# The order of the seven products, the x rows' buffers and the planner's prices in an eight-core encoder step

## The chip, the cores and the metric

The kernel runs on the 8 cores of one Trainium2 chip. Each core computes one of the eight prompt streams and two of the sixteen sample streams, with the same program and no talk between cores. The metric is the device time of the slowest core in microseconds. The engines are called as the profile calls them: PE (matmuls), PEld (PE's weight loads), DVE (vector), ACT (scalar), POOL (GpSimd), SP (the queue that issues most DMAs).

## The reference, cut to what matters

One encoder layer is applied to 8192 rows of 1024 values per prompt stream (and to 64 sample rows per core):

```python
z = x @ w_in                                   # u | v | B | C | x_in
v = layernorm_per_head(v); a = u * (mask(w_s) @ v + b_s)
cx = gc * xin; conv = causal width-3 over cx; b = gb * conv
x = layernorm(ALPHA * x + concat(a, b) @ w_out)
q = x @ w_q; p = softmax(q @ mem_k / 16)
x = layernorm(ALPHA * x + (p @ mem_v) @ w_mem_o)
x = layernorm(ALPHA * x + (silu(x @ w_gate) * (x @ w_up)) @ w_down)
```

## The kernel before, in words

**Tiles.** A core goes through 16 tiles of 512 rows. A tile has an M part and an F part. The M part is `front` (L1031: x rows in, transposed to `xT`, the v projection, four rounds m of conv and gating groups, the output projection, layernorm 0) and `attention` (L1173: scores, softmax, output projection, layernorm 1). The F part is the feed-forward: `ffn_plain` for the first three tiles, `ffn` (L1218) for the other thirteen. The M part of tile t+1 runs on PE in between the products of the F part of tile t. I call the place where `attention` of one tile ends and `front` of the next begins a junction; there the feed-forward of the tile before is in its down part.

**Seven products.** `ffn` multiplies 2x2 blocks with seven products instead of eight. `ORDER7` (L22) gives their order, 1, 2, 6, 7, 5, 3, 4, in the up part (L1240, for six groups p of hidden columns) and in the down part (L1315). Products 1, 6, 5 and 3 add up in one PSUM bank per matrix ("bank 1"), 7 and 4 in another ("bank 7"), 2 has its own. In the up part the bank's state is copied to SBUF by ACT (L1265) after products 1, 6 and 5 and added to another bank by DVE (L1270) after products 2, 5 and 4; after product 3 bank 1 is read as it is. `quarter` (L1205) then applies tanh (ACT, L1210), one DVE step (L1211) and the product into `hT` (POOL at L1215, or DVE where the operands are in PSUM). In the down part `resid` (L1302) adds a bank to the residual rows `xres` on DVE (L1307 the first time, L1310 after that); after product 5 both bank 1 and bank 7 are added.

**x rows.** `front` gets each 128-row part of x twice: as 32 bits into `xres` by SP, and converted to 16 bits by a DMA that POOL issues (L1037) into one of the two `x16` buffers, from which PE transposes it (`tr8`, L638 to L651; PE at L647, ACT's copy at L650). The same two buffers take in turn the 16-bit output of every layernorm tail (`ln_tail`, L955; ACT's copy at L976), so that there are twelve uses of two buffers in a tile: four x parts, four tails of layernorm 0, four of layernorm 1.

**The layernorm tail** of one part: DVE adds the projection (L993) and takes statistics (L952, L961, L962), POOL raises to the power -1/2 (L964), DVE applies mean and gain (L967) and scale and bias (L970), ACT converts (L976), PE transposes (L647), ACT copies out (L650).

**Order.** Nothing is ordered by hand. Each operation is recorded with a key (its place in the tile's PE work, L467; lower goes first) and a price in us, and `Sched.plan` (L121) simulates the engines once, while the program is built, with these prices and with fixed latencies between operations (L234). What it finds is the fixed order of each engine's queue; on the chip a queue runs in that order and waits where the plan was wrong. DMA issues stand in the queues of SP or POOL in the same way. `LEAD` (L1459) says by what part of a tile the M part's keys run ahead of the F part's.

Of the kernel before, what the change touches and what calls it, by code (L numbers as in the profile page):

```python
# [21 lines left out]
ORDER7 = (1, 2, 6, 7, 5, 3, 4)  # L22
# [52 lines left out]
class Sched:  # L75
# [55 lines left out]
    def plan(self):  # L131
# [58 lines left out]
        while left:  # L190
# [139 lines left out]
def c_pool(n):  # L330
    return 0.2 + 0.00225 * n
# [6 lines left out]
def build(NT):  # L338
# [54 lines left out]
    with contextlib.ExitStack() as st:  # L393
# [11 lines left out]
        NX16 = 2  # L405
# [11 lines left out]
        Pb = [T("Pb%d" % i, [128, 512], BF16) for i in range(2)]  # L417
# [222 lines left out]
        def tr8(src, sbuf_, SP, idt, ib, dst, dbufs, kind, dt):  # L640
# [8 lines left out]
            op("tensor", f, nb * 0.06, reads=[sbuf_, ib], writes=[L])  # L649
# [305 lines left out]
        def ln_tail(li, c, s):  # L955
# [55 lines left out]
        def softmax(L, SP, mask, dst, db):  # L1011
# [8 lines left out]
                                    for h in range(2)][-1], 2 * (c_act(256, 1) + 0.2), reads=[L, bm], writes=[bp, bd])  # L1020
            op("vector", lambda e: e.reciprocal(out=X6[0:SP, 4:6], in_=X6[0:SP, 2:4]), 0.1, reads=[bd], writes=[bd])
            if mask is not None:
                op("vector", lambda e: e.tensor_tensor(out=X6[0:SP, 4:6], in0=X6[0:SP, 4:6], in1=bmask[:, mask, :], op=ALU.mult),
                   0.1, reads=[bd, buf("bmask")], writes=[bd])
            op("scalar", lambda e: [e.activation(out=P[0:SP, h * 256:(h + 1) * 256], in_=P[0:SP, h * 256:(h + 1) * 256],
                                                 func=AF.Copy, scale=X6[0:SP, 4 + h:5 + h])
                                    for h in range(2)][-1], 2 * c_act(256, 1), reads=[bp, bd], writes=[bp])
# [3 lines left out]
        def front(c):  # L1031
# [16 lines left out]
            for s in subs:  # L1048
                L = lease("M")
                for j in range(2):  # L1050
                    def f(e, L=L, s=s, j=j):
                        for k in range(4):
# [8 lines left out]
                   4 * c_dve(128, True), reads=[L], writes=[b6])  # L1061
# [3 lines left out]
                   0.1, reads=[b4], writes=[bv])  # L1065
# [3 lines left out]
                                                                            op0=ALU.mult, op1=ALU.mult), 0.1, reads=[b4, br], writes=[bn])  # L1069
# [34 lines left out]
            for m in range(4):  # L1104
# [98 lines left out]
        sgc = [0]  # L1203

        def quarter(Cg, bg, Cu, bu_, psum, w, dst, hb):  # L1205
# [5 lines left out]
            op("vector", lambda e: e.scalar_tensor_tensor(out=g, in0=g, scalar=1.0, in1=Cg(), op0=ALU.add, op1=ALU.mult), c_dve(w, psum),  # L1211
# [6 lines left out]
        def ffn(c):  # L1218
# [5 lines left out]
            for o_, a_, c_, rd, wr in ((T1, B12, B11, h12 + h11, bT1), (T2, B22, T1, h22 + bT1, bT2), (B12, B22, B12, h22 + h12, h12),  # L1224
                                       (T4, B21, T2, bT2 + h21, bT4)):
                op("vector", lambda e, o_=o_, a_=a_, c_=c_: e.tensor_tensor(out=o_, in0=a_, in1=c_, op=ALU.subtract), c_dve(1024),
                   reads=rd, writes=wr)
            rhs = {1: (B11, h11), 2: (B21, h21), 6: (T2, bT2), 7: (B12, h12), 5: (T1, bT1), 3: (B22, h22), 4: (T4, bT4)}
            for p in range(6):
# [5 lines left out]
                for i in ORDER7:  # L1235
# [4 lines left out]
                    else:  # L1240
                        ks, ms = 256, 128
                        if i in (7, 3):
                            base = 1024
                        else:
                            nq = 2 if i in (6, 5) else 1
                            base = 0
                            ft, bf = fload(wscS[q:q + nq].rearrange("q p n -> p q n"), ["WG5_%d" % (q + z) for z in range(nq)])
                    R, rb = rhs[i]
                    for mat in range(2):
# [312 lines left out]
```

How the kernel before makes its waits and increments, by code:

```python
                def body(eng, ops=ops, e=e):  # L295
                    waited = {}
                    dwaited = {}
                    for o in ops:
                        best, dmadeps = o.deps
                        for pe_, d in best.items():
                            if waited.get(pe_, 0) < d.sig:
                                eng.wait_ge(sems[pe_], d.sig)
                                waited[pe_] = d.sig
                        for s, c in dmadeps.items():
                            if dwaited.get(s, 0) < c:
                                eng.wait_ge(dsems[s], c)
                                dwaited[s] = c
                        inst = o.fn(eng)
                        if o.dma:
                            inst.then_inc(dsems[o.stream], 16)
                        elif o.signal:
                            inst.then_inc(sems[e], 1)
                    if e == final_wait_eng:
                        for s, c in self.stream_cnt.items():
                            if dwaited.get(s, 0) < c:
                                eng.wait_ge(dsems[s], c)
```

## Time and profile before

| | us |
|---|---|
| median of 3 runs (lowest, highest) | 3566.37 (3562.93, 3567.62) |
| the profiled execution: its time | 3567.88 |
| its span on the slowest core, core 3 | 3566.0 |
| spans of the eight cores | 3530.2 to 3566.0 |
| PE busy on core 3 | 3238.7 (91%) |
| DVE, ACT, POOL busy | 2394.4, 1463.8, 1047.6 |
| start of the first x load of the junctions, tiles 6 and 7 | 1421.76 and 1618.29 |

A time is 1.9 us above its span. PE is the busiest engine by far, and its queue is in order, so the question at each place is which wait ended last before PE went on. The profile's granted clock of PE (PEclk) is a share of full speed: 1.00 is 2.4 GHz and 0.50 is 1.2 GHz; a value between is a mean over a stretch with both.

### The profile page before, as it was taken

What the parts mean: (1) busy time and instruction counts of PE and PEld (TensorE: products, weight loads), DVE (VectorE), ACT (ScalarE), POOL (GpSimd) and SP (SyncE); (2) the same over time, 40 slices, a digit from 0 to 9 for tenths busy, and PEclk for the clock granted to TensorE, in tenths of its full rate; (3) what the DMA queues carried; (4) which work ended last, traced back from release to release, by engine and by line L of the source; (5) the groups of instructions that cost most, each with busy time, mean ns of one, the idle gap of its engine ahead of it and who ended that gap; (6) DMA issues with size and microseconds to landing.
All of it is one profiled execution on the core that took longest, in us unless ns stands there. A gap on an engine that the chain in (4) does not pass through costs nothing.

```text
span 3566.0 us, 67199 instructions; the slowest of 8 cores (3530.2 to 3566.0 us)
## 1 busy us (share of the span) xinstructions
PE 3238.7 (91%) x20754; PEld 1909.2 (54%) x20754; DVE 2394.4 (67%) x4470; ACT 1463.8 (41%) x2718; POOL 1047.6 (29%) x914
## 2 busy tenths in 40 slices
PE   3667999998999999999999998999999898999986
PEld 2333444443446565565747465665647475655654
DVE  1636566677658677677777676677777776776764
ACT  2446353232333435353534434353535344353532
POOL 1100002213024242424334242424333242424243
PEclk8779999999999999999999999999999999999998
DMA  7785788877657686867777686867777686868675
GB/s 206 221 266 172 223 266 251 278 249 227 213 160 251 201 283 225 258 222 230 242 215 267 212 293 193 269 226 240 237 220 253 215 277 200 279 224 254 211 241 200
DMA packets 313737, 835.33 MB, mean 234 GB/s; under 512 B 27295, under 2 KB 104607, under 8 KB 313390
## 3 DMA queue, kind: packets, MB, share of 16 engines
q1 hardware_dynamic: 304094, 814.12, 70.2%
q0 software_dynamic: 9296, 16.91, 3.3%
q8 instruction: 177, 2.90, 0.3%
q14 instruction: 170, 1.39, 0.1%
HBM read 765.64 MB, written 82.19 MB: 238 GB/s over the span
## 4 chain that ended last, share of the span: by engine, by line
PE 68%; DVE 9%; DMA 8%; issue 6%; POOL 5%; SPq 2%; ACT 2%; DVEq 0%; POOLq 0%; ACTq 0%
PE bank L1259 20%; PE bank L1098 11%; PE bank L1003 9%; PE bank L1329 8%; PE bank L1185 5%; DMA x<-x_prompt 5%; PE bank L1404 4%; POOL small L964 4%; PE bank L1053 3%; DVE xres L970 2%; PE bank L647 2%; PE bank L1437 2%; DVE xres L993 2%; DVE small L952 2%; SPq L591 1%
## 5 line engine op out<-in xcount | busy, mean ns | idle before, releaser
L1098 PE MATMUL bank<-xT,mring 128*128 128x512 bf16 x2048 | 514.5, 382 | 9.2 <-DVE mixT L1142 8.8
L964 POOL TENSOR_TENSOR small<-small 128x1 f32<-128x1 f32 (+1 forms) x195 | 229.1, 1182 | 994.1 <-DVE small L962 875.2
L1003 PE MATMUL bank<-mring,mixT 128*128 128x512 bf16 x2048 | 510.3, 381 | 4.6 <-DVE cx L1117 3.5
L1215 POOL TENSOR_TENSOR hT<-snap,sg 128x512 f16<-128x512 f32 (+1 forms) x234 | 281.5, 1203 | 672.8 <-DVE sg L1211 613.7
L1270 DVE TENSOR_TENSOR snap<-bank,snap 128x512 f32<-128x512 f32 (+1 forms) x468 | 292.9, 640 | 127.4 <-ACT snap L1265 89.2
L1265 ACT ACTIVATE snap<-bank 128x512 f32<-128x512 f32 (+1 forms) x468 | 255.4, 557 | 298.0 <-PE bank L1259 289.3
L1259 PE MATMUL bank<-x2T,fring 128*128 128x256 f16 x2560 | 328.8, 273 | 7.0 <-DVE tb L1137 5.9
L1098 PEld LDWEIGHTS bank<-xT,mring 128*128 128x128 bf16 x2048 | 199.9, 98 | 197.9 <-issue 15.7
L1003 PEld LDWEIGHTS bank<-mring,mixT 128*128 128x128 bf16 x2048 | 200.5, 98 | 196.3 <-issue 11.0
L976 ACT ACTIVATE x<-xres 128x1024 bf16<-128x1024 f32 (+1 forms) x128 | 135.3, 1057 | 403.6 <-DVE xres L970 346.8
L993 DVE SCALAR_TENSOR_TENSOR xres<-xres,bank 128x512 f32<-128x512 f32 x280 | 191.2, 683 | 155.0 <-PE bank L1003 144.7
L952 DVE BATCH_NORM_STATS2 small<-xres 128x6 f32<-128x512 f32 x384 | 266.4, 694 | 36.1 <-DVE xres L993 0.5
L1259 PEld LDWEIGHTS bank<-x2T,fring 128*128 128x128 f16 x2560 | 247.8, 98 | 71.5 <-issue 7.8
L1210 ACT ACTIVATE sg<-snap 128x512 f32<-128x512 f32 (+1 forms) x234 | 138.0, 590 | 323.4 <-DVE snap L1270 312.1
L1185 PE MATMUL bank<-mring,xT 128*128 128x512 bf16 x1024 | 256.2, 384 | 7.7 <-ACT xT L650 4.6
L1259 PE MATMUL bank<-x2T,stg 128*128 128x256 f16 x2016 | 258.4, 274 | 3.1 <-DMA stg<-wscG 3.1
L1259 PE MATMUL bank<-Tb,fring 128*128 128x256 f16 x2032 | 258.2, 273 | 1.0 <-issue 0.4
L1329 PE MATMUL bank<-fring,hT 128*128 128x512 f16 x974 | 236.3, 379 | 1.2 <-DMA fring<-wscD 0.8
L1259 PEld LDWEIGHTS bank<-Tb,fring 128*128 128x128 f16 x2032 | 197.6, 98 | 57.9 <-issue 4.5
L1259 PEld LDWEIGHTS bank<-x2T,stg 128*128 128x128 f16 x2016 | 195.7, 98 | 53.5 <-issue 3.4
L970 DVE SCALAR_TENSOR_TENSOR xres<-xres,small,lnb 128x1024 f32<-128x1024 f32 x128 | 172.0, 1344 | 58.2 <-POOL small L964 58.0
L650 ACT ACTIVATE xT<-bank 128x1024 bf16<-128x1024 bf16 x128 | 130.1, 1023 | 192.6 <-PE bank L647 192.5
(207 smaller groups left out, 5282.1 us busy)
## 6 DMA issues: line engine op xcount, KB each, us to landing
mring<-wscM SPq DMA_DIRECT2D x338, 512.0 KB, 5.8
fring<-wscG SPq DMA_DIRECT2D x288, 512.0 KB, 5.9
stg<-wscG SPq DMA_DIRECT2D x215, 512.0 KB, 6.1
fring<-wscD SPq DMA_DIRECT2D x116, 512.0 KB, 5.0
stg<-wscD SPq DMA_DIRECT2D x89, 512.0 KB, 5.3
xres<-x_prompt SPq DMA_DIRECT2D x64, 512.0 KB, 8.9
y_prompt<-xres SPq DMA_DIRECT2D x64, 512.0 KB, 7.8
fring<-wscD SPq DMA_DIRECT2D x56, 384.0 KB, 4.4
```

The lines of the kernel that those rows point to most:

```text
L952: op("vector", lambda e: e.bn_stats(out=stl[li][0:c.SP, i, n * 6:(n + 1) * 6], in_=c.xr[0:c.SP, s, n * 512:(n + 1) * 512]), c_dve(512), re ...
L964: op("gpsimd", lambda e: e.tensor_tensor(out=m[0:SP, i, 3:4], in0=m[0:SP, i, 2:3], in1=mhalf[0:SP, 0:1], op=ALU.pow), 0.6, reads=[br, buf( ...
L970: op("vector", lambda e: e.scalar_tensor_tensor(out=xv, in0=xv, scalar=m[0:SP, i, 3:4], in1=lnb[li][0:SP, :], op0=ALU.mult, op1=ALU.add), ...
L993: op("vector", lambda e: e.scalar_tensor_tensor(out=x, in0=x, scalar=ALPHA, in1=bk(L)[0:c.SP, :], op0=ALU.mult, op1=ALU.add), c_dve(512, T ...
L1003: r = e.matmul(bk(L)[0:SP, :], lhsT=c.mixT[:, j * 4 + k, s * SP:(s + 1) * SP], rhs=t[:, k * 512:(k + 1) * 512], start=(j == 0 and k == 0), ...
L1098: r = e.matmul(bk(L)[:, 0:Tn], lhsT=tm[:, k * 256 + off:k * 256 + off + 128], rhs=c.xT[:, k, 0:Tn], start=(k == 0), stop=(k == 7))
L1185: r = e.matmul(bk(L)[:, :], lhsT=c.xT[:, j * 4 + k, s * 128:(s + 1) * 128], rhs=pa[j][0][:, k * 512:(k + 1) * 512], start=(j == 0 and k == ...
L1215: op(eng, lambda e: e.tensor_tensor(out=dst, in0=Cu().rearrange("p (f t) -> p f t", f=n), in1=g.rearrange("p (f t) -> p f t", f=n), op=ALU ...
L1259: r = e.matmul(bk(L)[:, fi * 256:(fi + 1) * 256], lhsT=ft[:, o:o + 128], rhs=R[:, k, :], start=(fresh and fi == 0 and k == 0), stop=(k == ...
L1265: op("scalar", lambda e, L=L, si=si, w=w: e.activation(out=sn(si)[:, 0:w], in_=bk(L)[:, 0:w], func=AF.Copy), c_act(w), reads=[L], writes=b ...
L1270: op("vector", lambda e, Lc=Lc, si=si, w=w: e.tensor_tensor(out=sn(si)[:, 0:w], in0=bk(Lc)[:, 0:w], in1=sn(si)[:, 0:w], op=ALU.add), c_dve ...
L1329: r = e.matmul(bk(L)[:], lhsT=opnd[c][0], rhs=ft[:, c * 512:(c + 1) * 512], start=(fresh and cg == 0 and c == 0), stop=(cg == 2 and c == n ...
```

## The change

`ORDER7` becomes 1, 2, 6, 7, 5, 4, 3. In the up part ACT copies bank 7 after product 7 instead of bank 1 after product 5, and DVE adds bank 1 to that copy after product 5. In the down part bank 7 is added to `xres` right after product 7 and bank 1 after product 5. The 16-bit x rows of a prompt tile go to four buffers: the two softmax buffers together (part 0), and the convolution rows `xin`, `tb` and `acc` (parts 1 to 3), each with a DMA stream of its own and a key that is lower by 0.4 tile. The layernorm tails then have the two `x16` buffers alone. The planner's prices and latencies are set anew; the bank copies, adds and residual adds get a key lower by 0.2; `LEAD` goes from 0.25 to 0.2, and the tail work of weight sums in tiles 0 to 2 is keyed 1.0 to 2.8 instead of 0.6 to 2.5.

```diff
-ORDER7 = (1, 2, 6, 7, 5, 3, 4)
+ORDER7 = (1, 2, 6, 7, 5, 4, 3)
...
-                lat = 0.02 if (s.eng == e and not o.dma and e == "tensor") else (0.08 if s.eng == e else 0.18)
+                lat = 0.02 if (s.eng == e and not o.dma and e == "tensor") else (0.1 if s.eng == e else 0.13)
...
-        Pb = [T("Pb%d" % i, [128, 512], BF16) for i in range(2)]
+        Pbt = T("Pb", [128, 1024], BF16)
+        Pb = [Pbt[:, i * 512:(i + 1) * 512] for i in range(2)]
...
-            op("gpsimd", lambda e: e.tensor_tensor(out=m[0:SP, i, 3:4], in0=m[0:SP, i, 2:3], in1=mhalf[0:SP, 0:1], op=ALU.pow), 0.6,
+            op("gpsimd", lambda e: e.tensor_tensor(out=m[0:SP, i, 3:4], in0=m[0:SP, i, 2:3], in1=mhalf[0:SP, 0:1], op=ALU.pow), 1.2,
...
-                                                              op0=ALU.subtract, op1=ALU.mult), c_dve(1024),
+                                                              op0=ALU.subtract, op1=ALU.mult), 1.4,
...
-                                                              op0=ALU.mult, op1=ALU.add), c_dve(1024),
+                                                              op0=ALU.mult, op1=ALU.add), 1.38,
...
-                xx, bx = nx16()
-                op("gpsimd", lambda e, s=s, xx=xx: e.dma_start(out=xx[0:SP, :], in_=c.rows[s * SP:(s + 1) * SP, :]), 1.0,
-                   writes=[bx], dma="xc%d" % ((xctr[0] - 1) % NX16), size=524288 if not smp else 262144)
+                if smp:
+                    xx, bx = nx16()
+                    bx = [bx]
+                else:
+                    xx = (Pbt[:], xin[:].bitcast(BF16), tb[:].bitcast(BF16), acc[:].bitcast(BF16))[s]
+                    bx = bufs(*(("P0", "P1"), ("xin",), ("tb",), ("acc",))[s])
+                op("gpsimd", lambda e, s=s, xx=xx: e.dma_start(out=xx[0:SP, :], in_=c.rows[s * SP:(s + 1) * SP, :]), 0.55,
+                   writes=bx, dma="xc%d" % (4 if smp else s), size=524288 if not smp else 262144, dk=-0.4)
...
-                       c_dve(Tn), reads=[bc, bch, buf("smallT")] + bufs("acc"), writes=bufs("acc"))
+                       0.15 + Tn * 0.002, reads=[bc, bch, buf("smallT")] + bufs("acc"), writes=bufs("acc"))
...
-                        if i in (1, 6, 5):
-                            si = {1: 0, 6: 2, 5: 4}[i] + mat
+                        if i in (1, 6, 7):
+                            si = {1: 0, 6: 2, 7: 4}[i] + mat
...
-                               reads=[L], writes=bufs("sn%d" % si))
-                        fin_ = {2: (2, 0), 5: (7, 4), 4: (7, 2)}.get(i)
+                               reads=[L], writes=bufs("sn%d" % si), dk=-PRI)
+                        fin_ = {2: (2, 0), 5: (1, 4), 4: (7, 2)}.get(i)
...
+                elif i == 7:
+                    for j in range(2):
+                        resid(Ls[j], 2 + j, 1, True)
                 elif i == 5:
                     for j in range(2):
-                        resid(Ls[j], 2 + j, 1, True)
-                    for j in range(2):
-                        resid(bank[(j, 7)], 2 + j, 1, False)
+                        resid(Ls[j], 2 + j, 1, False)
...
-        LEAD = 0.25
+        LEAD = 0.2
...
-                    sum_unit(u[0], u[1], u[2], 0.6 + 1.9 * n / len(units))
+                    sum_unit(u[0], u[1], u[2], 1.0 + 1.8 * n / len(units))
```

The other hunks set prices (for example 0.25 + 0.0021 n for POOL instead of 0.2 + 0.00225 n, 0.69 for the block subtractions at L1226, 0.42 for the subtractions in `hT`), give the copies, adds and residual adds `dk=-PRI` with PRI = 0.2, and keep the loaded pair of small weight blocks of group 5 for the product that follows later.

## Rows read from the trace of the kernel before

**Rows 1.** The page, part 1: busy us (share of the span), instructions.
```profile
PE 3238.7 (91%) x20754; PEld 1909.2 (54%) x20754; DVE 2394.4 (67%) x4470; ACT 1463.8 (41%) x2718; POOL 1047.6 (29%) x914
```
**Rows 2.** The page, part 4: the chain that ended last, by line.
```profile
PE bank L1259 20%; PE bank L1098 11%; PE bank L1003 9%; PE bank L1329 8%; PE bank L1185 5%; DMA x<-x_prompt 5%; PE bank L1404 4%; POOL small L964 4%; PE bank L1053 3%; DVE xres L970 2%; PE bank L647 2%; PE bank L1437 2%; DVE xres L993 2%; DVE small L952 2%; SPq L591 1%
```
**Rows 3.** Windows, one tile: stretch, length, busy PE PEld DVE ACT POOL, PEclk, DMA, GB/s.
```profile
1425.86:1622.40 196.54, 188.75 (x1266) 117.82 (x1266) 143.04 (x267) 85.80 (x165) 69.13 (x61) 0.98 0.75 240
```
**Rows 4.** Windows of 22 us at twelve junctions: the first, the fourth, their sum.
```profile
1016.65:1038.65 22.00, 20.20 (x129) 10.22 (x128) 12.95 (x35) 10.04 (x14) 5.70 (x7) 1.00 0.62 148
...
1614.29:1636.29 22.00, 14.35 (x82) 6.97 (x81) 12.68 (x29) 6.92 (x7) 4.61 (x6) 0.77 0.58 141
...
sum 264.00, PE 185.14 PEld 90.00 DVE 159.22 ACT 92.14 POOL 55.49; mean PE 15.43 PEld 7.50 DVE 13.27 ACT 7.68 POOL 4.62
```
**Rows 5.** Windows of 5 us inside the fourth junction.
```profile
1620.00:1625.00 5.00, 0.61 (x8) 0.46 (x8) 4.79 (x11) 1.96 (x2) 0.53 (x1) 0.73 0.88 218
1625.00:1630.00 5.00, 3.27 (x14) 1.64 (x15) 0.24 (x1) 1.02 (x1) 0.53 (x1) 0.50 0.51 80
1630.00:1635.00 5.00, 5.00 (x27) 2.24 (x25) 2.76 (x11) 0.73 (x1) 0.22 (x1) 0.74 0.13 19
```
**Rows 6.** Waits of PE, whole run: us in total, times, longest.
```profile
PE bank L647 <- ACT x L976: 66.8, 46, 6.1
PE bank L647 <- DMA x<-x_prompt: 49.1, 27, 4.4
PE bank L1053 <- ACT xT L650: 35.6, 14, 13.4
PE bank L549 <- DMA cx<-w_s: 22.0, 1, 22.0
...
PE bank L1329 <- DVE xres L1307: 2.9, 3, 2.1
...
PE bank L1259 <- ACT snap L1265: 1.1, 2, 0.9
...
PE bank L1259 <- DVE snap L1270: 0.7, 2, 0.5
```
**Rows 7.** Timeline of the fourth junction: start, us, engine, line [idle before <- releaser].
```profile
1606.74 1.27 DVE L967 SCALAR_TENSOR_TENSOR xres<-xres,small,lng 128x1024 f32<-128x1024 f32 x1
1606.96 1.46 POOL L964 TENSOR_TENSOR small<-small 128x1 f32<-128x1 f32 x1 [4.42 <-DVE small L962]
...
1611.70 1.28 DVE L967 SCALAR_TENSOR_TENSOR xres<-xres,small,lng 128x1024 f32<-128x1024 f32 x1
...
1618.29 0.64 POOL L1037 DMA_DIRECT2D x<-x_prompt  x1
...
1621.18 0.61 PE L647 MATMUL bank<-identh,x 128*128 128x128 f16 x8 [2.29 <-ACT x L976]
...
1625.25 1.01 PE L647 MATMUL bank<-identb,x 128*128 128x128 bf16 x8 [3.47 <-DMA x<-x_prompt]
...
1627.74 3.57 PE L1053 MATMUL bank<-mring,xT 128*128 128x512 bf16 x8 [1.48 <-ACT xT L650]
```
**Rows 8.** Line 1037, the 16-bit x loads: time from issue to landing.
```profile
DMA to landing us min/median/max: 3.1/5.1/12.3
```
**Rows 9.** Groups by shape, 1600 to 1800 us: busy, mean ns | idle before.
```profile
L967 DVE SCALAR_TENSOR_TENSOR xres<-xres,small,lng 128x1024 f32<-128x1024 f32 x8 | 11.1, 1392 | 0.2 <-issue 0.2
L970 DVE SCALAR_TENSOR_TENSOR xres<-xres,small,lnb 128x1024 f32<-128x1024 f32 x8 | 11.0, 1371 | 3.3 <-POOL small L964 3.1 <-DVE xres L967 0.2
...
L1123 DVE SCALAR_TENSOR_TENSOR acc<-cx,smallT,acc 128x512 f32<-128x512 f32 x8 | 9.0, 1119 | 0.7 <-ACT acc L1120 0.3
```
**Rows 10.** Line 964, the power on POOL: ns min/median/max of all 195.
```profile
L964 POOL TENSOR_TENSOR small<-small x195: 543/1455/1540, 147.8 to 3548.9; 128x1 f32<-128x1 f32 x192, 64x1 f32<-64x1 f32 x3
```
**Rows 11.** Timeline of the start: the last read of the constants in `xin`.
```profile
64.17 0.59 PE L537 MATMUL bank<-identf,xin 8*128 8x8 f32 x4
```
**Rows 12.** Windows of 30 us ahead of the junctions: the fourth of twelve.
```profile
1735.29:1765.29 30.00, 28.61 (x238) 20.96 (x237) 23.66 (x38) 22.81 (x46) 10.61 (x8) 1.00 0.60 197
```

More of the change, by code:

```diff
@@ L648, in f @@
                 return r
-            op("tensor", f, nb * 0.06, reads=[sbuf_, ib], writes=[L])
+            op("tensor", f, nb * 0.056, reads=(sbuf_ if isinstance(sbuf_, list) else [sbuf_]) + [ib], writes=[L])
             op("scalar", lambda e: e.activation(out=dst, in_=bk(L)[:].bitcast(dt)[:, 0:nb * SP].rearrange("p (c t) -> p c t", c=nb),
@@ L1019, in softmax @@
                                                  func=AF.Exp, bias=X6[0:SP, h:h + 1], accum_out=X6[0:SP, 2 + h:3 + h])
-                                    for h in range(2)][-1], 2 * (c_act(256, 1) + 0.2), reads=[L, bm], writes=[bp, bd])
-            op("vector", lambda e: e.reciprocal(out=X6[0:SP, 4:6], in_=X6[0:SP, 2:4]), 0.1, reads=[bd], writes=[bd])
+                                    for h in range(2)][-1], 1.2, reads=[L, bm], writes=[bp, bd])
+            op("vector", lambda e: e.reciprocal(out=X6[0:SP, 4:6], in_=X6[0:SP, 2:4]), 0.16, reads=[bd], writes=[bd])
             if mask is not None:
                 op("vector", lambda e: e.tensor_tensor(out=X6[0:SP, 4:6], in0=X6[0:SP, 4:6], in1=bmask[:, mask, :], op=ALU.mult),
-                   0.1, reads=[bd, buf("bmask")], writes=[bd])
+                   0.16, reads=[bd, buf("bmask")], writes=[bd])
             op("scalar", lambda e: [e.activation(out=P[0:SP, h * 256:(h + 1) * 256], in_=P[0:SP, h * 256:(h + 1) * 256],
                                                  func=AF.Copy, scale=X6[0:SP, 4 + h:5 + h])
-                                    for h in range(2)][-1], 2 * c_act(256, 1), reads=[bp, bd], writes=[bp])
+                                    for h in range(2)][-1], 0.92, reads=[bp, bd], writes=[bp])
             tr8(P[0:SP, :], bp, SP, identb, buf("identb"), dst, db, "M", BF16)
@@ L1060, in front @@
                 op("vector", lambda e, L=L, S6=S6: [e.bn_stats(out=S6[0:SP, h, :], in_=bk(L)[0:SP, h * 128:(h + 1) * 128]) for h in range(4)][-1],
-                   4 * c_dve(128, True), reads=[L], writes=[b6])
+                   1.0, reads=[L], writes=[b6])
                 op("vector", lambda e, S6=S6, M4=M4: [e.bn_aggr(out=M4[0:SP, h, :], in_=S6[0:SP, h, :]) for h in range(4)][-1], 0.63,
@@ L1064, in front @@
                 op("vector", lambda e, M4=M4, R4=R4: e.tensor_scalar(out=R4[0:SP, 0, :], in0=M4[0:SP, :, 1], scalar1=EPS, scalar2=None, op0=ALU.add),
-                   0.1, reads=[b4], writes=[bv])
+                   0.17, reads=[b4], writes=[bv])
                 op("gpsimd", lambda e, R4=R4: e.tensor_tensor(out=R4[0:SP, 1, :], in0=R4[0:SP, 0, :], in1=mhalf[0:SP, :], op=ALU.pow), 1.0,
@@ L1210, in quarter @@
             op("scalar", lambda e: e.activation(out=g, in_=Cg(), func=AF.Tanh), c_act(w), reads=[bg], writes=[b])
-            op("vector", lambda e: e.scalar_tensor_tensor(out=g, in0=g, scalar=1.0, in1=Cg(), op0=ALU.add, op1=ALU.mult), c_dve(w, psum),
+            op("vector", lambda e: e.scalar_tensor_tensor(out=g, in0=g, scalar=1.0, in1=Cg(), op0=ALU.add, op1=ALU.mult), c_dve(w, True) + (0.0 if psum else 0.12),
                reads=[bg, b], writes=[b])
@@ L1225, in ffn @@
                                        (T4, B21, T2, bT2 + h21, bT4)):
-                op("vector", lambda e, o_=o_, a_=a_, c_=c_: e.tensor_tensor(out=o_, in0=a_, in1=c_, op=ALU.subtract), c_dve(1024),
+                op("vector", lambda e, o_=o_, a_=a_, c_=c_: e.tensor_tensor(out=o_, in0=a_, in1=c_, op=ALU.subtract), 0.69,
                    reads=rd, writes=wr)
@@ L1270, in ffn @@
                             op("vector", lambda e, Lc=Lc, si=si, w=w: e.tensor_tensor(out=sn(si)[:, 0:w], in0=bk(Lc)[:, 0:w], in1=sn(si)[:, 0:w], op=ALU.add),
[L1271 removed]
+                               c_dve(w, True), reads=[Lc] + bufs("sn%d" % si), writes=bufs("sn%d" % si), dk=-PRI)
                     if i == 2:
@@ L1281, in ffn @@
                         op("vector", lambda e, p=p, nf=nf, fs=fs, fs2=fs2: e.tensor_tensor(
-                            out=Xb[:, fs, :], in0=hT[:, fs, 256:512], in1=hT[:, fs2, 256:512], op=ALU.add), c_dve(w),
+                            out=Xb[:, fs, :], in0=hT[:, fs, 256:512], in1=hT[:, fs2, 256:512], op=ALU.add), 0.42,
                            reads=[hb[(0, 1)], hb[(1, 1)]], writes=bufs("X_%d" % p))
@@ L1307, in resid @@
                     op("vector", lambda e: e.scalar_tensor_tensor(out=x, in0=x, scalar=ALPHA, in1=bk(L)[:], op0=ALU.mult, op1=ALU.add),
-                       c_dve(512, True), reads=[L] + bx, writes=bx)
+                       c_dve(512, True), reads=[L] + bx, writes=bx, dk=-PRI)
                 else:
-                    op("vector", lambda e: e.tensor_tensor(out=x, in0=bk(L)[:], in1=x, op=ALU.add), c_dve(512, True), reads=[L] + bx, writes=bx)
+                    op("vector", lambda e: e.tensor_tensor(out=x, in0=bk(L)[:], in1=x, op=ALU.add), c_dve(512, True), reads=[L] + bx, writes=bx, dk=-PRI)
             bank = {}
@@ L1338, in ffn @@
                         op("vector", lambda e, fs=fs: e.tensor_tensor(out=hT[:, fs, 0:256], in0=Xb[:, fs, :], in1=hT[:, fs, 0:256], op=ALU.subtract),
-                           c_dve(512 if p < 5 else 256), reads=bufs("X_%d" % p, "h00_%d" % p), writes=bufs("h00_%d" % p))
+                           0.42, reads=bufs("X_%d" % p, "h00_%d" % p), writes=bufs("h00_%d" % p))
                 elif i == 2:
@@ L1347, in ffn @@
                         op("vector", lambda e, fs=fs, fs2=fs2: e.tensor_tensor(out=hT[:, fs2, 0:256], in0=hT[:, fs2, 0:256], in1=hT[:, fs, 0:256], op=ALU.subtract),
-                           c_dve(512 if p < 5 else 256), reads=bufs("h10_%d" % p, "h00_%d" % p), writes=bufs("h10_%d" % p))
+                           0.42, reads=bufs("h10_%d" % p, "h00_%d" % p), writes=bufs("h10_%d" % p))
                 elif i == 6:
```

9 lines of the change are left out of this document (6 added, 3 removed).

## The prediction

> **What bounds the kernel now.** I read the busy times first: PE is busy 91% of the span, DVE 67%, nothing else over 54% [rows 1]. So PE sets the time, and what can be won is PE's idle time and the time that it runs at the lower clock. The chain of waits comes next: it is mostly PE's own lines, but 5% of the span, some 178 us, lies in the 16-bit x loads, and 4% in the power on POOL [rows 2]. Then one tile of the steady part: 196.5 us, PE busy 188.8, so 7.8 us idle [rows 3]. Windows along the tile show where these are: almost all at the junction. In the 22 us from 4 before the first x issue PE is busy 14.4 in the fourth; over twelve junctions the mean is 15.4 [rows 4]. One of the twelve, the first, has PE busy for 20.2 us at full clock: the first two x parts are wanted there while the plain feed-forward of tile 2 still has matmuls to offer. It is the nearest thing in this trace to a junction that is filled.
>
> The idle time costs twice. In the three 5 us windows behind it the granted clock is 0.73, 0.50 and 0.74 of 2.4 GHz, that is partly or wholly at 1.2 GHz, after PE had done only 0.61 us of work in the first of them [rows 5]. The busy time in them, times the missing share of the clock, is 0.61 x 0.27 + 3.27 x 0.50 + 5.00 x 0.26 = 3.1 us. A steady tile thus loses 7.8 + 3.1 = 10.9 us; eleven such junctions are 120 us.
>
> The timeline says why PE stands still [rows 7]. The layernorm tails follow each other every 4.96 us on DVE (L967 at 1606.74 and 1611.70). The third tail's transposes free an `x16` buffer, only then can POOL issue the x load (1618.29), and 6.96 us later PE transposes it (1625.25). PE waits 2.29 us for the last tail, 3.47 for the x rows and 1.48 for the copy to `xT`. Over the whole run these three waits are 66.8, 49.1 and 35.6 us, and every other wait of PE is smaller [rows 6].
>
> **The change part by part.**
>
> **x rows in four other buffers.** The loads no longer wait for a tail. `xin`, `tb` and `acc` are last read in the last round of `front`, more than half a tile before; the softmax buffers (part 0) when the last softmax is transposed, ahead of attention's eight output projections. A load lands 5.1 us after its issue in the median and 12.3 at worst [rows 8], so all four are there in time if POOL's queue reaches them. The number and size of the transfers stay; they move from the junction into the attention stretch, where the DMA engines are busy 0.60 at 197 GB/s [rows 12], so I price the move at nothing, and at 12.3 us once if a burst of weights meets them. On POOL the four issues of about 0.6 us move as well. What stands behind one whose buffer is not free is the next power (L964) or hidden product (L1215), and behind the power waits DVE's L970; that is the risk of this part. SP's queue is not touched by it. Of the 49.1 us I take 44 back. Of the 35.6 us for `xT` one piece of 13.4 is the start of the run; of the other 22 I take 12, since with all four parts present PE can transpose the next part while ACT copies the last.
>
> **Prices.** The plan believes that the tail takes 0.6 (power) and twice 1.21 us (L967, L970, (64 + 1024)/960 + 0.08); the trace has 1.455, 1.392 and 1.371 [rows 9, 10]. The planned chain is thus 0.86 + 0.18 + 0.16 = 1.2 us short per tail. PE's wait for a tail is 66.8/46 = 1.45 us in the mean [rows 6]: it stands in the queue about as much too early as the plan is short. With 1.2, 1.4 and 1.38 the plan is 0.24 us short. If every wait were only this error, four fifths would go, 54 us; if DVE is what PE waits for, nothing goes, and the wait is merely planned. I take 35, nearer the first, because the error explains the mean. L1123, two per round, was priced 0.68 and takes 1.119 [rows 9]; 0.15 + 1.02 is right, and none of PE's large waits hangs on it, so I count nothing for it.
>
> Of the power, the rows show 543 ns at the least and 1455 in the median [rows 10], and a power that starts 0.22 us after L967 and ends 0.41 after it [rows 7]. The Trainium skill (SBUF — State Buffer, Who interferes with whom) says that a DVE instruction with two SBUF inputs and a GpSimd instruction that reads SBUF exclude each other, the later waiting for the earlier's end. The trace agrees. By that rule 1.2 is not the power's price but that of L967 beside it. A bank-reading add, moved in between by its new priority, would let the power end some 0.9 us sooner.
>
> **Clock.** The 3.1 us per junction go when the idle time goes. Eleven junctions have 34; I take 24, in the proportion of the idle time that I take.
>
> **Order of the products.** Copies and adds stay as many. What they can give back is PE's wait for them: 1.1 + 0.7 in the up part, 2.9 in the down part, 4.7 in all [rows 6]; I take 3. The cost: product 3, now last, holds bank 1 until tanh and two DVE steps have read it. PE's next two products use the banks of 2 and 7, which are free by then. I count nothing; the bound from above is those same waits doubled, 5 us.
>
> **Priority of bank reads, LEAD.** The adds go ahead of the layernorm tail on DVE, which is busy 4.79 of 5 us in the worst window [rows 5]. What is late next is the tail, and with it the block subtractions and the first product of the next feed-forward. I price this and all other new waits at 10 us in the run, between nothing and the 45 us of the second rival.
>
> **Start.** Parts 1 and 3 of the first tile now wait for constants: `xin` is last read at 64.17 us [rows 11], where before two parts were loaded at once. PE waits 22.0 us for constants there anyway [rows 6], and the first weights take as long. Between nothing and one landing more, 12.3 us; I take 5.
>
> Sum: 44 + 12 + 35 + 24 + 3 - 10 - 5 = 103 us. The profiled execution took 3567.9 (span 3566.0), 1.5 above the median. 3567.9 - 103 = 3465.
>
> **Rivals.**
> **DVE takes over** the junction. Four tails there need 19.8 us of DVE (4 x 4.96), and the v projection's statistics come in between as soon as x is early. Then only the x wait itself goes, 49.1 less the 4 of the start: 3523. For it: DVE at 4.79 of 5. Against it: DVE has 0.24 of 5 us in the next window [rows 5], and 13.3 of 22 over a junction [rows 4], so it waits for x as well. 0.21.
>
> **Everything goes:** 49.1 + 22 + 66.8 + 34 + 4.7 = 177, 3391. It needs the tails shorter too, as where bank reads stand beside the power and let it end at 0.54 us. 0.06. It is the outcome towards which the port rule of the SBUF page points.
>
> **The loads stay late.** POOL's queue keeps each load behind products that wait for DVE, and x lands as now; nothing else moves by more than the spread: 3567. 0.05.
>
> **Slower: less cover.** `LEAD` 0.20 leaves a twentieth of a tile, about 5 us of the plan's 100, less of the old feed-forward's products for the junction, and the adds' priority delays the tails. If the front's groups can't fill that hole, because their banks are not drained while DVE is on the tails, each of eleven junctions is 5 us longer: 3568 + 55 = 3623. It decides from the point where PE has no product left before the last tail's transposes. Against it: the front offers PE the v projection and sixteen groups, well over the 19.8 us of the tails. 0.10.
>
> **How the numbers follow.** The forecast, 3465, has 0.58 and spreads from 3415 to 3505, by what I took of each wait. With the others 0.21, 0.06, 0.05 and 0.10. The range 3410 to 3560 leaves out the rivals of 0.06 and 0.10 and nearly all of 0.05. Under 0.2%, 7 us, a measurement of this kernel can't tell from no change. Faster 0.84, same 0.06, slower 0.10.
>
> **What would show it.** Right: in the 22 us windows PE is busy about 20 of 22 at clock 1.00, as in the first junction; the wait of L647 for x is under 5 us in the run; L647 for L976 about 30; a tile takes 188 to 190 us. The first step is wrong if the issues of line 1037 still stand at the junction; the second if L647 still waits over a microsecond for each tail; the rival of DVE is right if DVE is over 20 of 22 busy there. Waits of L1259 or L1329 for banks would contradict the product order. A longer stretch before 100 us would be the start's constants.

## The result

The changed kernel is faster: 0.9544 of the time before, 95% interval 0.9517 to 0.9572; a second set of runs on another chip gave 0.9559 (0.9540 to 0.9578). Against the median of 3566.4 us that is 3404 us; the profiled execution took 3403.04, span 3401.5 on core 7, where before it took 3567.88. So 165 us went, and 103 were forecast; the range ended at 3410. (Ratios are formed from executions in which no die ran at a lower clock than the other; two of the first four of the changed kernel did, which is why their plain median, 3427, is no measure of it, and where only two such executions are left, below, their times stand in place of a ratio.)

The page of the changed kernel, part 1 and part 4 (they answer to [rows 1, 2]; in this kernel L1269 is the up part's matmul line, L1339 the down part's):

```profile
PE 3187.3 (94%) x20754; PEld 1904.2 (56%) x20754; DVE 2408.8 (71%) x4470; ACT 1468.3 (43%) x2718; POOL 1053.2 (31%) x914
...
PE 84%; DMA 4%; DVE 4%; issue 3%; SPq 3%; POOL 2%; ACT 1%; DVEq 0%; POOLq 0%; ACTq 0%
PE bank L1269 25%; PE bank L1339 13%; PE bank L1004 12%; PE bank L1104 11%; PE bank L1191 6%; PE bank L1415 5%; PE bank L648 3%; PE bank L1059 3%; PE bank L1448 3%; SPq L592 1%; POOL small L965 1%; DMA wscM<-hT 1%; DMA mring<-wscM 1%; DMA wscM<-mring 1%; DMA snap<-w_down 0%
```

The x loads, 5% of the chain before, are no longer among its largest parts. Windows over ten tiles, from one x load to that ten tiles later, first of before, then of the changed kernel (stretch, length, busy PE, PEld, DVE, ACT, POOL, PEclk, DMA, GB/s):

```profile
1223.55:3206.59 1983.04, 1891.23 (x12662) 1180.27 (x12661) 1425.10 (x2660) 858.29 (x1640) 699.86 (x601) 0.98 0.75 239
```
```profile
1085.08:2943.01 1857.93, 1850.39 (x12663) 1174.96 (x12662) 1437.62 (x2661) 862.77 (x1641) 703.43 (x602) 1.00 0.80 255
```

These ten tiles hold the same matmuls to within one, and 125 of the 165 us. A tile went from 198.3 to 185.8 us. By the first block subtraction of the feed-forward (L1226 in before, L1233 here), the rest lies on both sides: that of tile 5 starts at 1407.9 us where it was 1434.4, and from that of tile 15 to the end of the span it is 138.3 us where it was 154.0. The runs below do not say for all of it which part won it. PE's idle time fell from 91.8 to 7.5 us, and its busy time by another 41 us at the same work, because the granted clock is 1.00, 2.4 GHz, throughout (0.98 before). That is the second price of idle time: 4.1 us a tile beside 8.4.

A junction of the changed kernel, as a window of 22 us (it answers to [rows 4]) and in the timeline [rows 7] (start, us, engine, line; L1059 is the v projection of the next tile, L1339 the old feed-forward's down part, L648 a transpose, L968 a step of a layernorm tail, L1317 a residual add):

```profile
1380.00:1402.00 22.00, 22.00 (x140) 11.44 (x138) 18.93 (x58) 13.89 (x22) 6.02 (x6) 1.00 0.65 198
```
```profile
1383.71 1.27 DVE L968 SCALAR_TENSOR_TENSOR xres<-xres,small,lng 128x1024 f32<-128x1024 f32 x1
...
1384.22 1.89 PE L1059 MATMUL bank<-mring,xT 128*128 128x512 bf16 x8
1384.91 0.68 DVE L1317 SCALAR_TENSOR_TENSOR xres<-xres,bank 128x512 f32<-128x512 f32 x1
...
1386.88 0.69 DVE L1317 SCALAR_TENSOR_TENSOR xres<-xres,bank 128x512 f32<-128x512 f32 x1
...
1387.46 1.03 PE L1339 MATMUL bank<-fring,Xb 128*128 128x512 f16 x4
1388.33 0.61 PE L648 MATMUL bank<-identh,x 128*128 128x128 f16 x8
1388.77 1.03 PE L1059 MATMUL bank<-mring,xT 128*128 128x512 bf16 x4
...
1389.45 1.27 DVE L968 SCALAR_TENSOR_TENSOR xres<-xres,small,lng 128x1024 f32<-128x1024 f32 x1
```

PE is busy all 22 us at full clock. Two tails follow each other at 5.74 us (L968 to L968), slower than the 4.96 of before, with two residual adds between them. PE does not wait for that: while a tail runs, it has two kinds of other work, the next tile's v projection (because x is there) and product 5 of the old feed-forward (because the adds have freed its bank).

PE's waits over the whole run, the largest and those that answer to [rows 6]:

```profile
PE bank L648 <- ACT x L977: 26.2, 11, 7.0
...
PE bank L1059 <- ACT xT L651: 11.9, 1, 11.9
...
PE bank L1269 <- DVE Tb L1233: 7.4, 2, 6.5
...
PE bank L1269 <- ACT snap L1275: 5.2, 6, 1.8
...
PE bank L648 <- DMA acc<-x_prompt: 2.1, 1, 2.1
...
PE bank L648 <- DMA xin<-x_prompt: 0.9, 1, 0.9
```

Of the 26.2 us for tails only 0.4 lie after 1000 us. The x loads now land in 8.1 us in the median, against 5.1 [rows 8], and PE waits for them only in the first tile: the 2.1 and 0.9 us above.

### The profile page after: what moved, and what is told of

Read it like the earlier page. It is cut to its first block, busy times and chain, and to the rows that moved or that the text cites. A ratio compares the mean times of both kernels' runs of the same rounds, so it can differ in the third digit from the quotient of the medians.

```text
span 3401.5 us, 67086 instructions; the slowest of 8 cores (3386.6 to 3401.5 us)
## 1 busy us (share of the span) xinstructions
PE 3187.3 (94%) x20754; PEld 1904.2 (56%) x20754; DVE 2408.8 (71%) x4470; ACT 1468.3 (43%) x2718; POOL 1053.2 (31%) x914
## 4 chain that ended last, share of the span: by engine, by line
PE 84%; DMA 4%; DVE 4%; issue 3%; SPq 3%; POOL 2%; ACT 1%; DVEq 0%; POOLq 0%; ACTq 0%
PE bank L1269 25%; PE bank L1339 13%; PE bank L1004 12%; PE bank L1104 11%; PE bank L1191 6%; PE bank L1415 5%; PE bank L648 3%; PE bank L1059 3%; PE bank L1448 3%; SPq L592 1%; POOL small L965 1%; DMA wscM<-hT 1%; DMA mring<-wscM 1%; DMA wscM<-mring 1%; DMA snap<-w_down 0%
## 5 line engine op out<-in xcount | busy, mean ns | idle before, releaser
L1269 PE MATMUL bank<-x2T,fring 128*128 128x256 f16 x2560 | 324.7, 273 | 6.8 <-ACT mixT L651 2.4
L1269 PEld LDWEIGHTS bank<-x2T,fring 128*128 128x128 f16 x2560 | 248.1, 98 | 80.0 <-issue 13.9
L1269 PE MATMUL bank<-Tb,fring 128*128 128x256 f16 x2032 | 256.3, 273 | 5.1 <-ACT snap L1275 4.2
L1269 PE MATMUL bank<-x2T,stg 128*128 128x256 f16 x2016 | 253.8, 273 | 4.2 <-DVE snap L1280 1.6
L1339 PE MATMUL bank<-fring,hT 128*128 128x512 f16 x974 | 244.0, 379 | 0.0
L1269 PEld LDWEIGHTS bank<-Tb,fring 128*128 128x128 f16 x2032 | 196.8, 98 | 59.3 <-issue 7.9
L1269 PEld LDWEIGHTS bank<-x2T,stg 128*128 128x128 f16 x2016 | 195.4, 98 | 59.4 <-issue 9.2
L1218 DVE SCALAR_TENSOR_TENSOR sg<-sg,snap 128x512 f32<-128x512 f32 (+1 forms) x234 | 181.5, 776 | 16.8 <-ACT sg L1217 16.4
L971 DVE SCALAR_TENSOR_TENSOR xres<-xres,small,lnb 128x1024 f32<-128x1024 f32 x128 | 163.9, 1280 | 40.3 <-POOL small L965 40.2
```

The lines of the kernel that those rows point to most:

```text
L1269: r = e.matmul(bk(L)[:, fi * 256:(fi + 1) * 256], lhsT=ft[:, o:o + 128], rhs=R[:, k, :], start=(fresh and fi == 0 and k == 0), stop=(k == ...
L1339: r = e.matmul(bk(L)[:], lhsT=opnd[c][0], rhs=ft[:, c * 512:(c + 1) * 512], start=(fresh and cg == 0 and c == 0), stop=(cg == 2 and c == n ...
```

## The experiments

All ratios are to the kernel before, measured beside each run. The us behind a ratio are that ratio's distance from 1 times 3566. Times per tile are a tenth of the distance between the x loads ten tiles apart.

**One part at a time, on the kernel before.**

The x rows' part:
```diff
-                xx, bx = nx16()
+                    xx = (Pbt[:], xin[:].bitcast(BF16), tb[:].bitcast(BF16), acc[:].bitcast(BF16))[s]
...
-                   writes=[bx], dma="xc%d" % ((xctr[0] - 1) % NX16), size=524288 if not smp else 262144)
+                   writes=bx, dma="xc%d" % (4 if smp else s), size=524288 if not smp else 262144, dk=-0.4)
```


> The kernel before with the x rows' part alone: the four other buffers, streams, the key lower by 0.4 and the issue price 0.55; old order of products, old prices, old keys. By the sum of the prediction it is worth 44 (x) + 12 (xT copy) + 12 (half of the clock's part) - 5 (start) = 63 us, ratio 0.982. Rival theory, filler: with x present PE has the v projection to do while the tails run, so the wait for the tails and the clock's loss go as well, whatever the prices; then it is worth 110 to 140 us, ratio 0.961 to 0.969, and PE's wait of L648 for L977 falls under 10 us between 1000 and 3200 us (41 before). Second rival, DVE bound: 45 us, ratio 0.987.

Measured 0.9741 (0.9723 to 0.9758), 92 us; a tile takes 189.0 us. Between the forecast's 63 and the filler theory's 110. PE's waits of this kernel between 1000 and 3200 us, the three largest:

```profile
PE bank L648 <- ACT x L977: 12.7, 26, 1.0
PE bank L648 <- ACT xT L651: 10.1, 10, 1.4
PE bank L648 <- DVE small L953: 6.6, 11, 0.9
```

In the same stretch of before the two largest were:

```profile
PE bank L647 <- ACT x L976: 38.3, 32, 2.3
PE bank L647 <- DMA x<-x_prompt: 33.3, 18, 4.4
```

Two thirds of the wait for the tails went without a new price for any step of a tail. So most of it was no error of the plan: PE waited for a tail because it had nothing else that was ready.

The same with the old key and issue price, so that only buffers and streams are new:
```diff
-                op("gpsimd", lambda e, s=s, xx=xx: e.dma_start(out=xx[0:SP, :], in_=c.rows[s * SP:(s + 1) * SP, :]), 0.55,
-                   writes=bx, dma="xc%d" % (4 if smp else s), size=524288 if not smp else 262144, dk=-0.4)
+                op("gpsimd", lambda e, s=s, xx=xx: e.dma_start(out=xx[0:SP, :], in_=c.rows[s * SP:(s + 1) * SP, :]), 1.0,
+                   writes=bx, dma="xc%d" % (4 if smp else s), size=524288 if not smp else 262144)
```


> The kernel before with the four x buffers and their streams alone; the loads keep their old key (0 for -0.4) and issue price (1.0). If the wait for a buffer was all that kept x late, the ratio is that of x alone, 0.974, and a tile takes 189 us. If the earlier key is needed to get the load past the other work of POOL's queue, 0.985 or more.

Measured 0.9731 (0.9701 to 0.9761), 188.8 us a tile, and the wait for the tails is 12.9 us: the same with no new price at all. The buffers are the whole part, as far as can be seen, and the earlier key adds nothing that can.

The prices and latencies:
```diff
-    return 0.2 + 0.00225 * n
+    return 0.25 + 0.0021 * n
...
-                                                              op0=ALU.subtract, op1=ALU.mult), c_dve(1024),
+                                                              op0=ALU.subtract, op1=ALU.mult), 1.4,
...
```


> The kernel before with the new prices and latencies alone. By the sum of the prediction: 35 (wait for the tails) + 12 (half of the clock's part) = 47 us, ratio 0.987. By the filler theory the wait for the tails is no error of the plan but a lack of other work: 0 to 15 us, ratio 0.996 to 1.000, and PE's wait for L976 stays within a quarter of 41 us between 1000 and 3400 us.

Measured 0.9953 (0.9935 to 0.9970), 17 us of the 47. Its waits between 1000 and 3200 us:

```profile
PE bank L647 <- DMA x<-x_prompt: 37.4, 12, 4.3
PE bank L647 <- ACT x L976: 30.6, 23, 2.3
```

At the tails PE waits less (30.6, in before 38.3), and at the x rows a little longer (37.4, in before 33.3). A queue planned better is little help where there is nothing to put in.

The order of the products:
```diff
-ORDER7 = (1, 2, 6, 7, 5, 3, 4)
+ORDER7 = (1, 2, 6, 7, 5, 4, 3)
-                        fin_ = {2: (2, 0), 5: (7, 4), 4: (7, 2)}.get(i)
+                        fin_ = {2: (2, 0), 5: (1, 4), 4: (7, 2)}.get(i)
...
```


> The kernel before with the new order of the seven products and the reads of their banks alone. By the prediction 3 us, at most 5 either way: ratio 0.999 to 1.001. If the order gave more room to the plan at the junction (the bank of product 5 read by one step and not by two before the next product needs it), 10 to 30 us: ratio 0.992 to 0.997.

Measured 3555 and 3563 us, beside 3552 to 3563 of before: no difference that can be seen, and no interval.

The keys, first together (all of the diff), then the priority by itself (its first part, on copies, bank adds and residual adds), then the priority on the residual adds alone, then LEAD:
```diff
+        PRI = 0.2
...
-                       c_dve(512, True), reads=[L] + bx, writes=bx)
+                       c_dve(512, True), reads=[L] + bx, writes=bx, dk=-PRI)
...
-        LEAD = 0.25
+        LEAD = 0.2
-                    sum_unit(u[0], u[1], u[2], 0.6 + 1.9 * n / len(units))
+                    sum_unit(u[0], u[1], u[2], 1.0 + 1.8 * n / len(units))
```


> The kernel before with the keys alone: bank copies, adds and residual adds ahead by 0.2, LEAD 0.2 for 0.25, weight sums of tiles 0 to 2 keyed 1.0 to 2.8. By the prediction new waits of 10 us, ratio 1.003; by the rival of less cover 5 us for each of eleven junctions, 55 us, ratio 1.015, since x still comes late here; if the keys are what fills the junction, under 0.99.

> The kernel before with the priority of bank reads alone (copies, adds and residual adds of the feed-forward keyed 0.2 lower), LEAD and weight sums as before. Theory: it is DVE's late reads of the banks that keep the old feed-forward's products out of the junction, and the priority lets PE run them while the tails go on; then it has most of the 83 us that the keys had together, ratio 0.977 to 0.983, and PE's wait for L976 falls under 10 us. Rival: LEAD does it, since less lead puts more of the old feed-forward after the junction; then this run is within 0.5% of before.

> The kernel before with the priority on the residual adds of the down part alone (two of the four places); the copies and adds of the up part keep their keys. Theory: it is the residual adds behind the layernorm tails that hold product 5 of the down part back (its first matmul stands at 1631 in before, 7 us behind the add that frees its bank), so this has nearly all of the priority's gain: ratio 0.975 to 0.980. Rival: the up part's copies and adds, which are more (12 and 12 per group of columns), matter: 0.99 or more here.

> The kernel before with LEAD 0.20 for 0.25 alone. The prediction's slower rival: 5 us less of the old feed-forward at each of eleven junctions, 55 us, ratio 1.015. The other theory: the plan only shifts which products stand at the junction, 0.997 to 1.003.

Measured: all keys 0.9766 (0.9745 to 0.9787), 83 us, where a loss was expected; the priority alone 0.9758 (0.9718 to 0.9797); the residual adds' priority alone 0.9786 (0.9742 to 0.9829); LEAD alone 0.9955 (0.9929 to 0.9981). So most of the keys' gain on this kernel is the residual adds', 76 of 83 us; their interval leaves 15 us either way, too much to say that the copies and adds of the up part have none. The timelines of the fourth junction of before and of a junction of the kernel with the residual adds' priority alone say how (PE's line is L1329 in the first, L1330 in the second; adds are L1310 and L1307, L1311 and L1308):

```profile
1616.65 1.28 DVE L967 SCALAR_TENSOR_TENSOR xres<-xres,small,lng 128x1024 f32<-128x1024 f32 x1
...
1619.64 0.69 DVE L1310 TENSOR_TENSOR xres<-bank,xres 128x512 f32<-128x512 f32 x1
...
1623.96 1.28 DVE L1307 SCALAR_TENSOR_TENSOR xres<-xres,bank 128x512 f32<-128x512 f32 x2
...
1631.11 2.62 PE L1329 MATMUL bank<-stg,Xb 128*128 128x512 f16 x8
```
```profile
1407.44 1.28 DVE L967 SCALAR_TENSOR_TENSOR xres<-xres,small,lng 128x1024 f32<-128x1024 f32 x1
...
1408.63 1.28 DVE L1311 TENSOR_TENSOR xres<-bank,xres 128x512 f32<-128x512 f32 x2
...
1412.43 1.33 DVE L1308 SCALAR_TENSOR_TENSOR xres<-xres,bank 128x512 f32<-128x512 f32 x2
...
1414.05 1.27 DVE L967 SCALAR_TENSOR_TENSOR xres<-xres,small,lng 128x1024 f32<-128x1024 f32 x1
...
1417.99 1.03 PE L1330 MATMUL bank<-fring,Xb 128*128 128x512 f16 x4
...
1421.01 0.64 POOL L1037 DMA_DIRECT2D x<-x_prompt  x1
```

In before the adds stand behind all four tails, and product 5 (operand `Xb`), which needs the bank that the second pair frees, comes 12.8 us after the x load is issued (1618.29 [rows 7]). With the priority the adds stand between the tails, and product 5 is running before the x load is issued: PE has work while x comes. The tails are not what got shorter: around the adds they are 6.61 us apart (L967 at 1407.44 and 1414.05). Next to none of this was in the list of PE's waits of before, 2.9 us for L1307 [rows 6]. There PE waits for x and for tails, because the plan had put product 5 behind the late adds. In the kernel with LEAD 0.20 alone, where PE comes to product 5 earlier (2.3 us after the x load at the junction shown), the same hold does show, once a tile between 1000 and 3200 us:

```profile
1410.81 0.64 POOL L1037 DMA_DIRECT2D x<-x_prompt  x1
...
1413.09 1.86 PE L1330 MATMUL bank<-fring,Xb 128*128 128x512 f16 x4 [3.45 <-DVE xres L1308]
```
```profile
PE bank L1330 <- DVE xres L1308: 39.3, 11, 3.8
```

Both fillers together:
```diff
-                xx, bx = nx16()
+                    xx = (Pbt[:], xin[:].bitcast(BF16), tb[:].bitcast(BF16), acc[:].bitcast(BF16))[s]
...
+        PRI = 0.2
...
```


> The kernel before with the x rows' part and the priority of bank reads (0.2), nothing else: old order, prices, LEAD and weight sums. If these two are the whole mechanism (x gives PE the next tile's products, the priority gives it the old feed-forward's), the ratio is that of the whole change without prices, 0.968, or better, down to 0.955. If LEAD, order and prices carry a part of their own, 0.969 to 0.974, no better than x alone (0.974).

Measured 0.9665 (0.9641 to 0.9689), 119 us, 186.6 us a tile. The two explain three quarters of the whole; they are 92 and 86 alone, so they overlap by a third. In the steady tiles they are nearly everything: 11.7 of the 12.5 us a tile.

**One part taken out of the changed kernel.**

The x rows back in the two 16-bit buffers:
```diff
-                    xx = (Pbt[:], xin[:].bitcast(BF16), tb[:].bitcast(BF16), acc[:].bitcast(BF16))[s]
+                xx, bx = nx16()
...
```


> The changed kernel with the x rows back in the two 16-bit buffers of the layernorm tails (old streams, key and issue price). Taken alone, x was worth 92 us (0.9741), the keys 83 (0.9766), the prices 17 (0.9953), 192 together where the whole change has 163. If the parts overlap only at the ceiling of PE's work, this run keeps keys and prices, 83 + 17 = 100 us, ratio 0.972, and x is worth 63 at the end. If the keys make x unnecessary (either fills the junction), 0.955 to 0.962. If the keys need x, over 0.98.

The old prices and latencies:
```diff
-                                                              op0=ALU.subtract, op1=ALU.mult), 1.4,
+                                                              op0=ALU.subtract, op1=ALU.mult), c_dve(1024),
...
```


> The changed kernel with all prices and latencies as before, but x, order and keys new. x and keys add up to 175 us alone, over the ceiling: then the prices are worth nothing any more, ratio 0.954 to 0.958. If the prices are worth their 17 us on top, 0.959 to 0.961. If right prices are what lets the other parts work together, 0.965 or more.

The old order and its bank reads:
```diff
-ORDER7 = (1, 2, 6, 7, 5, 4, 3)
+ORDER7 = (1, 2, 6, 7, 5, 3, 4)
...
```


> The changed kernel with the old order of the seven products and the old reads of their banks. By the prediction 3 us: ratio 0.954 to 0.956 against before. If the order is worth something only in a kernel whose PE is full, 0.957 to 0.965.

The old keys, all three (the diff), and then each of the three by itself:
```diff
-        PRI = 0.2
+        PRI = 0.0
...
-        LEAD = 0.2
+        LEAD = 0.25
...
-                    sum_unit(u[0], u[1], u[2], 1.0 + 1.8 * n / len(units))
+                    sum_unit(u[0], u[1], u[2], 0.6 + 1.9 * n / len(units))
```


> The changed kernel with the old keys: no priority of bank reads, LEAD 0.25, weight sums at 0.6 to 2.5. Sum of x and prices: 92 + 17 = 109 us, ratio 0.969. If the keys are worth their 83 us only while x comes late, 0.955 to 0.960.

> The changed kernel without the priority of bank reads (PRI 0), LEAD and weight sums as in it. Without all keys it was 0.970, that is 46 us less gain. If the priority is what the keys are worth at the end too, 0.966 to 0.970; if it is a second way to fill the junction, which x fills already, 0.955 to 0.958, and the 46 us belong to LEAD and the weight sums.

> The changed kernel with LEAD 0.25 for 0.20. Alone, 0.20 was worth 0.45%. Same here: 0.958 to 0.960. If a filled junction no longer cares which products stand in it: 0.953 to 0.956.

> The changed kernel with the weight sums of tiles 0 to 2 keyed 0.6 to 2.5 as before. It can only act before 1000 us. Without all keys the steady part began 28 us later (first load of xin at 1113.7 and not at 1085.1); if that is the sums, 0.960 to 0.963; if not, 0.953 to 0.957.

| kernel | ratio (interval) | us a tile |
|---|---|---|
| the change | 0.9544 (0.9517 to 0.9572) | 185.8 |
| without x rows | two runs, 3498 us | 195.3 |
| without prices | 0.9678 (0.9623 to 0.9734) | 189.0 |
| without order | 0.9635 (0.9611 to 0.9658) | 187.8 |
| without keys | 0.9704 (0.9675 to 0.9733) | 187.8 |
| without the priority | 0.9611 (0.9579 to 0.9642) | 187.8 |
| LEAD 0.25 | 0.9712 (0.9668 to 0.9757) | 186.9 |
| without the sums' keys | 0.9599 (0.9560 to 0.9639) | 185.8 |

Nothing became worthless. The x rows are worth about 95 us at the end too; keys, prices and order without them are even slower than the keys alone (3498 us, where the keys alone had 3470 and 3475). That is about 0.984 of the runs of before beside it, over the 0.98 put down for keys that need x. Prices and order, 17 us and nothing alone, cost 0.8% to 1.3% when one of them is taken out here, some 27 to 48 us (of the three runs without prices two took 3433 and 3436 us, 30 more than the change, one 3459). The priority is worth 0.5% to 0.7% here, where it was worth 2.4% alone, and 2.0 us a tile. The sums' keys change nothing in a tile; without them the first `xin` load of the steady part comes 10 us later, and the 14 to 20 us of the ratio are within the two intervals. PE's waits say what order and prices act on. Without the order, then without the prices, both between 1000 and 3100 us:

```profile
PE bank L1266 <- ACT snap L1272: 12.4, 23, 1.2
```
```profile
PE bank L1269 <- DVE snap L1280: 16.8, 10, 2.2
```

In the changed kernel the same two are 0.2 and 1.6 in that stretch, and in before at most 0.9 each. These are the bank copies and adds that the order is about. But a filled junction alone does not bring them out. In the kernel with x and the priority only, which has the old order and the old prices, they are as small as in the change, in the same stretch:

```profile
PE bank L1266 <- ACT snap L1272: 0.5, 2, 0.3
PE bank L1266 <- DVE snap L1277: 0.3, 1, 0.3
```

That kernel has 186.6 us a tile, less than the change without the order (187.8) or without the prices (189.0). So what order and prices are worth when taken out is not what they add to x and the priority: there order, prices, LEAD and the sums' keys add 0.8 us a tile together, and the rest of their some 40 us lies outside the ten tiles. Each run is a new plan of the whole kernel; which setting makes which plan wait at the banks was not tested. Without x PE waits for the x rows as in before, no longer for the tails, and at a new place:

```profile
PE bank L647 <- DMA x<-x_prompt: 41.2, 21, 3.7
PE bank L1263 <- DVE Tb L1227: 31.5, 8, 5.5
```

The second is the next feed-forward's first product, waiting for the block subtractions behind the tails: the forecast's "what is late next", met here where x comes late, and again below with too little LEAD.

The size of LEAD's part is not settled by its ratio: in its three runs two or four cores have spans of 3440 to 3467 us and all others at most 3425, and a tile takes only 1.1 us longer. Its first loads of the steady part come 27 us later than in the changed kernel (`xin` at 1112.1 for 1085.1).

**LEAD once more, and the change beside it.**
```diff
-        LEAD = 0.2
+        LEAD = 0.15
```


> The changed kernel with LEAD 0.15 for 0.20. LEAD 0.25 was slower than 0.20 (0.971 against 0.954), so if the trend goes on this beats both kernels: under 0.950. If 0.20 already leaves nothing to win, since a tile takes 185.8 us and PE is 99.5% busy in it, 0.953 to 0.957. If too little lead lets the next feed-forward wait for its layernorm tails, over 0.960.

> The changed kernel once more, on the chip of the run beside it, so that the two stand against the same runs of the kernel before: 0.954 as at first, 0.952 to 0.958.

Measured 0.9916 (0.9886 to 0.9946) for LEAD 0.15 and 0.9559 (0.9540 to 0.9578) for the change beside it: 0.15 gives four fifths back. A tile takes 194.6 us; the clock over ten tiles is 0.98 again; and PE has one large wait between 1000 and 3200 us, once a tile:

```profile
PE bank L1269 <- DVE Tb L1233: 42.7, 11, 4.3
```

This is the forecast's slower rival at another setting: the tails end so late against the old feed-forward that PE has no product left before the next one's block subtractions. At 0.20 the same wait comes twice in the run, 7.4 us.

No version of these beats the changed kernel.

## Why the prediction was wrong

The step that failed outright is "Priority of bank reads, LEAD": it was put at a loss of 10 us, and alone it is a gain of 83. Beside it the x rows were sized too small and the prices too large. In the order of the prediction:

**What bounds the kernel: right place, ceiling too low.** The loss was at the junctions, and it went there: 125 of 165 us in ten tiles. But the ceiling of 10.9 us a tile came from one tile of 196.5 us [rows 3] and one junction's clock [rows 5]. Ten tiles give 198.3 in the mean, 9.2 us of idle time and, by the busy time of the same matmuls before and after, 4.1 us of clock. 13.3 us a tile was to be had, and 12.5 were won. The same window over ten tiles could have been read beforehand for the first half of this.

**x rows: right, but sized 63 for 92.** The loads no longer wait, and behind the first tile PE does not wait for them. What was too small is what hangs on them. The 66.8 us of waits for tails [rows 6] were put down to the plan's error of 1.2 us a tail, because the mean wait of 1.45 us is so near it. The near agreement of the two numbers misled: with x there and the old prices, two thirds of that wait went. The runs put it down to missing work. The signs that were named for this step came: PE is busy 22.0 of 22 us at clock 1.00, and it waits 3.0 us for x in the run.

**Prices: 47 forecast, 17 alone.** The same error, from the other side: most of the wait for the tails was missing work and not the plan's error. Taken out of the change they cost 30 to 48 us, but by waits that neither before nor the kernel with x and the priority has.

**Order: 3 forecast, nothing alone, 27 to 32 when taken out at the end.** The working took PE's waits for bank reads in before, 4.7 us, as the most that could be had. That bound holds for the plan of before. In the plan of the changed kernel the old order waits 12.4 us at the banks. The sign that was to contradict the order, waits for the up part's banks, is there in small: 8.3 us in the run (5.2 and 3.1) for 1.8 in before, all but 1.8 of them behind 3100 us.

**Keys: -10 forecast, +83 alone, 52 to 57 at the end.** This is the step that failed, and in its sign. It asked what the adds in front of the tails delay, and found the tails. It did not ask what the adds hold up where they were: product 5, through its bank. PE's list of waits could not show that. The timeline did: two pairs of adds behind the last tail, product 5 behind both. Of the 10 us for new waits 7.4 can be found, those for the block subtractions.

**Start: about right.** `xin` is read at 58.99 us and its x load issued at 60.16; PE's busy time in the first 400 us is 261.4 us against 260.6, so the loads' later start costs nothing that can be seen.

**The rivals.** "Everything goes", 3391, had 0.06 and was the nearest, 13 us off, but not by its mechanism: the power still takes 1454 ns in the median (1455 before [rows 10]), and the tails became slower, not shorter. The adds came to stand behind L968 and not in its place beside the power, so the rule of the Trainium skill (SBUF — State Buffer, Who interferes with whom) that the prediction drew on is neither borne out further nor contradicted by this. The DVE rival fell: DVE is busy 18.9 of 22 us at the junction, more than before, and PE does not wait for it. "The loads stay late" fell with the first step. "Less cover" was real, at LEAD 0.15, and 0.20 stands just short of it.

What was wrong in the sum is thus one habit in four places: each part was given the wait that carries its name, and a share of it. The parts act on one thing, what PE can run while the tails take their 20 us, and any of them lets several named waits go at once; what a further part is worth depends on the parts that are there. That x and the adds' priority are such fillers is shown by the runs with each alone and both. That order and prices act through the bank reads in this change is shown by the waits that return without them; that these waits, 12.4 and 16.8 us, are all that they are worth is not shown, nor which of the new settings makes them needed.

## What to carry to other kernels

Where an in-order queue was planned with simulated times, its waits show only the order that the plan chose; look in the timeline for work that could fill a stall, and for what holds that work back on other engines. Price a stall by all that goes with it, clock included, over ten repetitions and not one. What a part costs when it is taken out of a planned kernel is not what it adds to a smaller set: compare with the smallest set that has the main effect. A parameter that is worth something may stand close to a cliff: a twentieth of a tile less LEAD gave back 0.036 of the 0.044.

## What was not expected of the hardware

The cost of the lower clock is larger than the three windows behind one junction show, 4.1 us a tile for 3.1: over ten tiles the same 12,662 matmuls took 1891 us of busy time at a mean granted clock of 0.98 and 1850 at 1.00. And PE of the profiled core held 2.4 GHz for those 1858 us with 99.6% of them busy.
